# Weights laid out by the host slot by slot: a 1 MB load as 128 runs of 8 KB instead of 512 of 2 KB

## The chip, the cores and the metric

The kernel runs on one core of one Trainium2 chip. The metric is the time of the whole program on the device in microseconds (us). Three runs of the kernel before gave 2315.74, 2316.72 and 2320.39 us; the median is 2316.72 us.

## What is computed

One inference step of a decoder trunk of two layers, all in float32, for 256 tokens of a prompt and 8 sequences of 8 tokens (T = 320 tokens, D = 1024 features). Cut to what matters here:

```python
mod = silu(c) @ w_ada[layer] + b_ada[layer]              # conditioning, 6 pieces of D
h = rmsnorm(x) * (1 + sc_m) + sh_m
out = gated_deltanet_and_hgrn2(h @ ab_w_in) @ ab_w_out   # layer 0
out = mamba2_ssd(h @ ssd_w_in) @ ssd_w_out               # layer 1
x = x + g_m * out
h = rmsnorm(x) * (1 + sc_f) + sh_f
scores = sigmoid(h @ router_w)                           # 16 experts, group-limited top 2
y = sum over experts e: (silu(h @ gate[e]) * (h @ up[e]) * combine[e]) @ down[e]
x = x + g_f * y
```

The weights (w_ada, the mixers' projections, 16 experts of gate, up and down for each layer) are read once. They make up most of the 390 MB that the DMA engines move.

## The kernel before, in words

The program is written engine by engine, with semaphores between the engines; nothing is scheduled by a compiler, and each engine runs its instructions in the order of the code. Activations lie feature by partition: x and h hold 8 blocks of 128 features, each 320 tokens wide (`DK * T` columns).

**The ring of slots.** Weights stream through a ring of 8 slots (`SLOTS`) at the end of the tile `pool`. A slot is 2048 float32 per partition (`SLOT`), 1 MB over 128 partitions. SyncE (SP) issues one DMA for each slot in `load` (L368), and from the ninth load on it first waits until TensorE (PE) has freed the slot that is 8 loads back (`weights_used`). PE takes the slots in the same order (`next_slot`). So a load can be at most 8 slots ahead of PE. At two points per layer SP also waits for something else: `ring_opens`, because the slots' memory is used by the mixer's state work in between, and `mixer_done` before the output projection's weights.

**What a slot holds.** For w_ada, ab_w_in, ssd_w_in and the output projections: 4 blocks of 128 rows by 512 columns (`BANK`), cut from a matrix with 1024, 4104, 5152 or 6144 columns. `load_square` walks over such squares. For an expert: gate and up take 2 slots each (4 blocks of 128 rows by 512), down takes 2 (2 blocks of 128 rows by 1024). In the slot a partition holds the rows k*128+p of the blocks k side by side. In memory these rows are apart, so that each partition's part of a load is read in 4 pieces of 2 KB (2 pieces of 4 KB for down).

**The other transfers.** c_t, x, the router and two narrow tails (`ab_tail`, `dt_tail`) are loaded once at the start by SP, in pieces of one row of one block each: 36 B for c_t, 1280 B for x, 64 B, 32 B and 128 B for the router and the tails. Three DMA queues are in use: q1 carries what SP issues (weights, and the experts' token rows from x_rows), q10 what ScalarE (ACT) issues (the experts' outputs to y_rows), q0 what GpSimd (POOL) issues. POOL scatters the tokens' rows to `x_rows` in DRAM before the experts (10 indirect DMAs of 64 rows of 4 KB, `exchange`, L490), and gathers them back from `y_rows` after the last expert (10 gathers, L497). It also stores the states and, at the end, y from h (L472).

**Order around the experts.** PE's order is: conditioning, token turning, then gate, up and down of 16 experts. After the last expert PE still multiplies three groups of w_ada for the next layer (`COND_BACK`), and SP goes on to load for the next layer while POOL gathers. VectorE (DVE) waits for all 10 gathers (L1962) before it combines them. The final norm, and in layer 0 all of layer 1, comes behind that.

Of the kernel before, what the change touches and what calls it, by code (L numbers as in the profile page):

```python
# [25 lines left out]
P = 128  # L26
D = 1024
DK = D // P
PROMPT = 256
SEQS, SEQ_LEN = 8, 8  # L30
T = PROMPT + SEQS * SEQ_LEN
# [3 lines left out]
MODS = 1 + SEQS  # L35
TAPS = 4
PAD = TAPS - 1
# [16 lines left out]

E = 16
# [4 lines left out]
SLOT = 2048  # L60
SLOTS = 8
BANKS = 4
BANK = 512
# [6 lines left out]
COND_MIXED = ([(0, 8), (0, 9)], [(1, 8), (1, 9)])  # L70
# [72 lines left out]
def trunk_program(nc, a, out):  # L143
    with ExitStack() as ctx:
        def sb(name, cols, parts=P):
            return ctx.enter_context(nc.sbuf_tensor(name, [parts, cols], F32))
# [23 lines left out]
        def K(name, parts=P):  # L170
            at, n = CONST[name]
            return const[0:parts, at:at + n]
# [10 lines left out]
        after = K("after", C)  # L183
# [11 lines left out]
        def slot(n):  # L195
            at = RING + (n % SLOTS) * SLOT
            return pool[:, at:at + SLOT]
# [40 lines left out]
        k = Plan((0, ab_free), (ab_lo_end, pool_cols))  # L238
# [52 lines left out]
        o = Plan((0, MOD1_AT - 2100))  # L291
# [9 lines left out]
        cond_in = sem("cond_in")  # L301
        x_in = sem("x_in")
        tails_in = sem("tails_in")
# [5 lines left out]
        weights_in = [sem(f"weights_in{i}") for i in range(SLOTS)]  # L309
# [37 lines left out]
        left_weights_in = by_layer("left_weights_in")  # L347
# [10 lines left out]
        @block.sync  # L358
        def _(sp):
            n = Count()  # L360

            def load(src):

                i = n.n.get(id(weights_used), 0)
                if i >= SLOTS:
                    sp.wait_ge(weights_used, n.at(weights_used, 1 - SLOTS))
                n.up(weights_used)
                sp.dma_start(slot(i).rearrange("p (k n) -> p k n", n=src.shape[-1]), src) \  # L368
                    .then_inc(weights_in[i % SLOTS], 16)

            def load_cond(groups):
                for layer, g_ in groups:
                    load_square(a["w_ada"][layer], [g_ * BANK], DK)

            def load_square(w, cols, nk):

                wk = w.rearrange("(k p) n -> p k n", p=P)
                for c0 in cols:
                    for k0 in range(0, nk, 4):
                        load(wk[:, k0:k0 + 4, c0:c0 + BANK])  # L380

            def experts(layer):
                wg, wu, wd = a["moe_w_gate"][layer], a["moe_w_up"][layer], a["moe_w_down"][layer]

                def gate_up(e):
                    for w in (wg, wu):
                        wk = w[bass.ds(e, 1)].rearrange("o (k p) n -> p (o k) n", p=P)
                        for k0 in (0, 4):
                            load(wk[:, k0:k0 + 4, :])

                def down(e):
                    wk = wd[bass.ds(e, 1)].rearrange("o (k p) n -> p (o k) n", p=P)
                    for k0 in (0, 2):
                        load(wk[:, k0:k0 + 2, :])
# [12 lines left out]
                gate_up(1)  # L407
                down(0)
                with sp.Fori(0, TURNS) as i:
                    with n.repeat(i, TURNS, {weights_used: 6 * EXPERTS_A_TURN, xe_turned: EXPERTS_A_TURN}):  # L410
                        for j in range(EXPERTS_A_TURN):
                            e = i * EXPERTS_A_TURN + (2 + j)
                            tokens(e, j % 2)
                            gate_up(e)
                            down(i * EXPERTS_A_TURN + (1 + j))
                for e in range(2 + TURNS * EXPERTS_A_TURN, E):
                    tokens(e, e % 2)
                    gate_up(e)
                    down(e - 1)
                down(E - 1)  # L420
                n.up(xe_turned, 2)
                load_cond(COND_BACK[layer])
                sp.wait_ge(overflow_known, layer + 1)
                with sp.If(sp.value_load(overflow[0:1, layer:layer + 1], min_val=0, max_val=1) > 0):
                    with sp.Fori(0, E) as e:

                        sp.wait_ge(left_weights_free[layer], e + 1)
                        for i, w in enumerate((wg, wg, wu, wu, wd, wd)):
                            wk = w[bass.ds(e, 1)].rearrange("o (k p) n -> p (o k) n", p=P)
                            nk = wk.shape[1] // 2  # L430
                            sp.dma_start(slot(i).rearrange("p (k n) -> p k n", k=nk), wk[:, i % 2 * nk:(i % 2 + 1) * nk, :]) \
                                .then_inc(left_weights_in[layer], 16)
                    sp.wait_ge(left_weights_free[layer], E + 1)

            sp.dma_start(cs[:, :].rearrange("p (k n) -> p k n", k=DK), a["c_t"].rearrange("(k p) n -> p k n", p=P)).then_inc(cond_in, 16)
            load_cond(COND_FIRST[0][:1])
            for dst, src in ((const, a["consts"]), (small, a["small"])):
                sp.dma_start(dst[:, :], src).then_inc(consts_in, 16)
            load_cond(COND_FIRST[0][1:])
            sp.dma_start(x[:, :].rearrange("p (k n) -> p k n", k=DK), a["x_t"].rearrange("(k p) n -> p k n", p=P)).then_inc(x_in, 16)  # L440
            for dst, src, k_ in ((router, a["router_w"], DK), (ab_tail, a["ab_w_in"][0][:, AB_TAIL_AT:AB_TAIL_AT + AB_TAIL], DK),
                                 (dt_tail, a["ssd_w_in"][0][:, SSD_IN - SH:SSD_IN], DK)):
                sp.dma_start(dst[:, :].rearrange("p (k n) -> p k n", k=k_), src.rearrange("(k p) n -> p k n", p=P)).then_inc(tails_in, 16)
            load_cond(COND_NORM[0])
            load_square(a["ab_w_in"][0], [0, 512, 1024, 1536] + [AB_TAIL_AT + AB_TAIL + BANK * i for i in range(4)], DK)
            for layer, w_out, nk in ((0, a["ab_w_out"][0], DK), (1, a["ssd_w_out"][0], SX)):
                if layer == 1:
                    load_cond(COND_NORM[1])
                    load_square(a["ssd_w_in"][0], [BANK * i for i in range(4, 10)] + [BANK * i for i in range(4)], DK)

                sp.wait_ge(ring_opens, layer + 1)
                if layer == 0:
                    load_cond(COND_MIXED[0][:1])
                    load_square(a["w_ada"][0][0:BANK], [COND_MIXED[0][1][1] * BANK], DK // 2)
                    sp.wait_ge(mixer_done, 1)
                    load_square(a["w_ada"][0][BANK:D], [COND_MIXED[0][1][1] * BANK], DK // 2)
                else:
                    load_cond(COND_MIXED[1])
                    sp.wait_ge(mixer_done, 2)
                load_square(w_out, (0, BANK), nk)  # L460
                experts(layer)


# [1 line left out]
        def _(pool_eng):  # L465
            n = Count()

            def store(dst, src):

                pool_eng.wait_ge(out_ready, n.up(out_ready))  # L470
                n.up(stored, 16)
                pool_eng.dma_start(dst, src).then_inc(stored, 16)  # L472
# [61 lines left out]
                               SSS[q % 2].rearrange("p (b n) -> p b n", b=SEQS)).then_inc(stored_state[q % 2], 16)  # L534
            store(out["ssd_p"], ST)
            exchange(1)
            store(out["y"].rearrange("(k p) n -> p k n", p=P), h[:, :].rearrange("p (k n) -> p k n", k=DK))
            pool_eng.wait_ge(stored, n.at(stored))
            for i in range(2):
                pool_eng.wait_ge(stored_state[i], 16 * SG // 2)  # L540
# [1493 lines left out]

_WEIGHTS = ("w_ada", "ab_w_in", "ab_w_out", "ssd_w_in", "ssd_w_out", "moe_w_gate", "moe_w_up", "moe_w_down")


def _constants():  # L2040
# [100 lines left out]
```

## Time and profile before

| | |
|---|---|
| median of three runs | 2316.72 us |
| span of the profiled execution (its own time) | 2319.4 us |
| PE busy | 1974.0 us, 85% |
| DVE, ACT, POOL busy | 600.3, 302.9, 53.9 us |
| moved by DMA | 390.01 MB, mean 168 GB/s |
| packets | 162097, of them 161376 under 8 KB |

The profiled execution is 2.7 us (0.1%) longer than the median of the runs. "Share" of a queue or of the DMA is the time that its packets took, divided by the time of 16 DMA engines; it can go slightly above 1 since packets overlap. "PEclk" is TensorE's granted clock as a share of 2.4 GHz. The queues q8 and q14 fetch instructions and play no part.

### The profile page before, as it was taken

The page shows a single profiled execution, that of the slowest core. Times are in us where ns is not written, and L with a number is a line of the kernel's source. Part 1 is how long each engine was busy: PE and PEld are TensorE (multiplying, and loading weights), DVE is VectorE, ACT ScalarE, POOL GpSimd, SP SyncE. Part 2 cuts the span into 40 slices and gives each one's busy share as a digit, 9 for nine tenths or more (in the row PEclk, how much of TensorE's full clock was granted, in tenths as well). Part 3 has the DMA queues.
Part 4 walks back from the last instruction along what each step waited for, and adds up shares of the span by engine and source line. Part 5 has one row for each costly group of instructions (what it writes and reads, how often), then busy time and mean ns, then how long its engine had stood idle before and what let it go on. Part 6 is the DMA issues. An engine that isn't in the chain of part 4 may idle for free.

```text
span 2319.4 us, 19065 instructions
## 1 busy us (share of the span) xinstructions
PE 1974.0 (85%) x7290; PEld 1146.4 (49%) x7290; DVE 600.3 (26%) x1226; ACT 302.9 (13%) x538; POOL 53.9 (2%) x68
## 2 busy tenths in 40 slices
PE   7999578758889999999689989999979599999972
PEld 2566378757453444444246655556636344444431
DVE  0230533374230000000234214575620300000004
ACT  1121201021011111111012210110000111111110
POOL 0000000000001000000100000000000100000001
PEclk9999655565889999999889985555589799999995
DMA  9880100010838888888823220220074188888842
GB/s 333 244 244 1 45 1 1 5 73 5 290 109 298 291 301 309 289 311 291 245 87 132 79 69 4 73 73 36 15 257 145 56 310 308 287 308 298 296 151 56
DMA packets 162097, 390.01 MB, mean 168 GB/s; under 512 B 10848, under 2 KB 12000, under 8 KB 161376
## 3 DMA queue, kind: packets, MB, share of 16 engines
q1 hardware_dynamic: 145776, 321.13, 40.7%
q0 software_dynamic: 11632, 50.98, 6.4%
q10 hardware_dynamic: 4608, 16.78, 1.8%
q8 instruction: 56, 0.92, 0.2%
q14 instruction: 25, 0.20, 0.0%
HBM read 339.87 MB, written 48.99 MB: 168 GB/s over the span
## 4 chain that ended last, share of the span: by engine, by line
PE 77%; DVE 9%; issue 6%; ACT 3%; DMA 3%; POOL 1%; DVEq 0%; SPq 0%; ACTq 0%; POOLq 0%
PE bank L944 29%; PE bank L587 18%; PE bank L657 5%; PE bank L612 4%; PE bank L892 2%; PE bank L897 2%; PE bank L868 2%; PE bank L887 1%; PE bank L636 1%; PE bank L730 1%; PE bank L884 1%; PE bank L628 1%; PE bank L697 1%; PE bank L936 1%; ACT pool L1296 1%
## 5 line engine op out<-in xcount | busy, mean ns | idle before, releaser
L944 PE MATMUL bank<-pool 128*128 128x512 f32 x1536 | 684.1, 598 | 35.1 <-PE bank L944 12.3
L944 PEld LDWEIGHTS bank<-pool 128*128 128x128 f32 x1536 | 285.6, 191 | 391.9 <-issue 385.8
L587 PE MATMUL bank<-h,pool 128*128 128x320 f32 x1280 | 354.2, 438 | 5.2 <-PE bank L587 5.2
L587 PEld LDWEIGHTS bank<-h,pool 128*128 128x128 f32 x1280 | 244.4, 192 | 113.6 <-issue 16.7
L612 PE MATMUL bank<-pool,cs 128*9 128x512 f32 x384 | 175.9, 612 | 14.3 <-DMA small<-small_in 12.0
L1935 DVE COPY pool<-bank 128x512 f32<-128x512 f32 x32 | 22.1, 691 | 506.1 <-PE bank L966 506.1
L657 PE MATMUL bank<-pool 64*64 64x64 f32 (+2 forms) x920 | 118.0, 327 | 22.2 <-DVE pool L1582 16.9
L657 PEld LDWEIGHTS bank<-pool 64*64 64x64 f32 (+2 forms) x920 | 114.7, 238 | 27.6 <-DVE pool L1582 18.3
L612 PEld LDWEIGHTS bank<-pool,cs 128*9 128x9 f32 x384 | 33.9, 93 | 145.1 <-issue 132.5
L1941 DVE TENSOR_TENSOR pool<-bank,pool 128x512 f32<-128x512 f32 x32 | 22.1, 691 | 244.7 <-PE bank L944 244.7
L587 PE MATMUL bank<-pool 128*128 128x320 f32 x256 | 71.3, 441 | 8.0 <-DMA pool<-ssd_w_out_in 7.6
L1296 ACT ACTIVATE pool<-bank 128x512 f32<-128x512 f32 x64 | 34.8, 594 | 274.1 <-PE bank L936 274.1
L892 PEld LDWEIGHTS bank<-pool 128*128 128x128 f32 x256 | 55.8, 330 | 23.7 <-issue 23.7
L1313 ACT ACTIVATE pool<-bank 128x512 f32<-128x512 f32 x64 | 38.2, 597 | 220.2 <-PE bank L944 220.2
L936 PE MATMUL bank<-const,pool 128*128 128x128 f32 x256 | 35.1, 281 | 35.5 <-DMA pool<-x_rows 25.2
L587 PEld LDWEIGHTS bank<-pool 128*128 128x128 f32 x256 | 49.5, 194 | 29.3 <-issue 9.9
L1465 DVE SCALAR_TENSOR_TENSOR pool<-pool,small 128x344 f32<-128x344 f32 x108 | 62.3, 576 | 3.8
L936 PEld LDWEIGHTS bank<-const,pool 128*128 128x128 f32 x256 | 28.1, 143 | 59.8 <-issue 34.4
L892 PE MATMUL bank<-pool 128*128 128x8 f32 x256 | 57.3, 362 | 0.0
L897 PE MATMUL bank<-pool 64*128 64x512 f32 x64 | 56.1, 1067 | 0.0
L628 PE MATMUL bank<-h,const 128*128 128x320 f32 x80 | 31.2, 559 | 27.3 <-ACT h L1098 25.2
L1303 ACT ACTIVATE pool<-bank 128x512 f32<-128x512 f32 x32 | 19.1, 598 | 230.9 <-PE bank L944 230.9
(334 smaller groups left out, 1526.7 us busy)
## 6 DMA issues: line engine op xcount, KB each, us to landing
pool<-moe_w_gate_in SPq DMA_DIRECT2D x64, 1024.0 KB, 7.7
pool<-moe_w_up_in SPq DMA_DIRECT2D x64, 1024.0 KB, 7.0
pool<-moe_w_down_in SPq DMA_DIRECT2D x64, 1024.0 KB, 5.1
pool<-w_ada_in SPq DMA_DIRECT2D x48, 1024.0 KB, 8.7
pool<-ssd_w_in_in SPq DMA_DIRECT2D x20, 1024.0 KB, 5.6
pool<-ab_w_in_in SPq DMA_DIRECT2D x16, 1024.0 KB, 12.1
pool<-x_rows SPq DMA_DIRECT2D x32, 512.0 KB, 5.7
y_rows<-pool ACTq DMA_DIRECT2D x32, 512.0 KB, 7.3
```

Source lines behind the costliest of these rows:

```text
L587: mm = pe.matmul(b[:, 0:T], ws[kk // 4][:, kk % 4, mt * P:(mt + 1) * P], rhs[:, kk * T:(kk + 1) * T], start=(kk == 0), stop=(kk == nk - 1))
L612: mm = pe.matmul(b[0:MODS, :], cs[:, (k0 + kk) * MODS:(k0 + kk + 1) * MODS], w[:, kk, :], start=(k0 + kk == 0), stop=(k0 + kk == DK - 1))
L628: mm = pe.matmul(b[:, 0:T], ones, h[:, kk * T:(kk + 1) * T], start=(kk == 0), stop=(kk == DK - 1))
L657: mm = pe.matmul(b[0:parts, (i - i0) * width:(i - i0 + 1) * width], lhs(i), rhs(i), start=True, stop=True)
L868: pe.matmul(b[0:C, 0:T], SEL[:, (gi * SHPG + hh) * C:(gi * SHPG + hh + 1) * C], G, start=True, stop=True).then_inc(dve_full, 1)
L892: mm = pe.matmul(reads[:, o:o + SEQ_LEN], states[:, s_ * BANK + j * P:s_ * BANK + (j + 1) * P], Cf[:, PROMPT + s_ * SEQ_LEN:PROMPT + (s_ + ...
L897: pe.matmul(b[:, :], BM[:, s_ * P:(s_ + 1) * P], XEND[:, PC * BANK:CHUNKS * BANK], start=True, stop=True).then_inc(dve_full, 1)
L936: mm = pe.transpose(b[:, (kk - k0) * P:(kk - k0 + 1) * P], XE[q][:, kk * P:(kk + 1) * P], ident)
L944: mm = pe.matmul(b[:, :], lhs[:, kk * CAP:(kk + 1) * CAP], ws[kk // per][:, kk % per, col:col + BANK], start=(kk == 0), stop=(kk == nk - 1))
L1296: act.activation(XT[q][:, i * BANK:(i + 1) * BANK], b[:, :], ACT.Copy).then_inc(act_free, 1)
L1313: act.activation(YE[q][:, i * BANK:(i + 1) * BANK], b[:, :], ACT.Copy).then_inc(act_free, 1)
L1465: ins = stt(cv, up[:, j:j + CVW], w[:, f * TAPS + j:f * TAPS + j + 1], cv, ALU.mult, ALU.add)
```

## The change

The host lays out every weight matrix slot by slot (`_slots`), so that the 2048 values which a partition takes into a slot lie side by side in DRAM, and the 128 partitions of a load follow each other. A load is then 128 runs of 8 KB instead of 512 of 2 KB (or 256 of 4 KB). c_t, x, the router and both tails are laid out likewise (`_rows`), one run per partition: 288 B, 10 KB, 512 B, 256 B and 1 KB. y is stored as h lies, 10 KB per partition, and turned on the host. All instructions of all engines are the same and stand in the same order as before; only the source patterns of the DMAs differ (and the destination's for y), and line numbers past 368 are smaller by some. What each slot holds, and so the computation, is the same.

```diff
-                sp.dma_start(slot(i).rearrange("p (k n) -> p k n", n=src.shape[-1]), src) \
-                    .then_inc(weights_in[i % SLOTS], 16)
+                sp.dma_start(slot(i), src).then_inc(weights_in[i % SLOTS], 16)
...
-            def load_square(w, cols, nk):
-
-                wk = w.rearrange("(k p) n -> p k n", p=P)
-                for c0 in cols:
-                    for k0 in range(0, nk, 4):
-                        load(wk[:, k0:k0 + 4, c0:c0 + BANK])
+            def load_square(w, groups, parts=None):
+                for g_ in groups:
+                    for k0 in parts or range(w.shape[1]):
+                        load(w[g_, k0])
...
                 def gate_up(e):
                     for w in (wg, wu):
-                        wk = w[bass.ds(e, 1)].rearrange("o (k p) n -> p (o k) n", p=P)
-                        for k0 in (0, 4):
-                            load(wk[:, k0:k0 + 4, :])
+                        for k0 in range(2):
+                            load(w[bass.ds(e, 1), k0].rearrange("o p n -> p (o n)"))
...
-            sp.dma_start(cs[:, :].rearrange("p (k n) -> p k n", k=DK), a["c_t"].rearrange("(k p) n -> p k n", p=P)).then_inc(cond_in, 16)
+            sp.dma_start(cs[:, :], a["c_t"]).then_inc(cond_in, 16)
...
-            sp.dma_start(x[:, :].rearrange("p (k n) -> p k n", k=DK), a["x_t"].rearrange("(k p) n -> p k n", p=P)).then_inc(x_in, 16)
+            sp.dma_start(x[:, :], a["x_t"]).then_inc(x_in, 16)
...
-            store(out["y"].rearrange("(k p) n -> p k n", p=P), h[:, :].rearrange("p (k n) -> p k n", k=DK))
+            store(out["y"], h[:, :])
...
+def _rows(w):
+
+    return np.asarray(w).reshape(-1, P, w.shape[-1]).transpose(1, 0, 2).reshape(P, -1)
+
+
+def _slots(w, width):
+
+    w = np.asarray(w)
+    k = SLOT // width
+    w = w.reshape(-1, w.shape[-2] // (k * P), k, P, w.shape[-1] // width, width)
+    return w.transpose(0, 4, 1, 3, 2, 5).reshape(w.shape[0], w.shape[4], w.shape[1], P, SLOT)
```

## Rows read from the trace of the kernel before

**Rows 1.** The page: busy time by engine.

```profile
PE 1974.0 (85%) x7290; PEld 1146.4 (49%) x7290; DVE 600.3 (26%) x1226; ACT 302.9 (13%) x538; POOL 53.9 (2%) x68
```

**Rows 2.** PE's waits: line, what ended them, us in total, times, longest.

```profile
PE bank L936 <- DMA pool<-x_rows: 25.2, 2, 23.9
...
PE bank L587 <- DMA pool<-ssd_w_out_in: 7.6, 1, 7.6
```

**Rows 3.** DVE's wait for the gathers, same columns.

```profile
DVE pool L1962 <- DMA pool<-y_rows,pool: 35.7, 2, 27.1
```

**Rows 4.** Two pieces of the chain that ended last: start us, us, what.

```profile
763.50 7.12 PE bank L944 x16
...
787.86 7.12 PE bank L944 x16
```

**Rows 5.** Landing times of the w_ada loads, one tile's view.

```profile
DMA to landing us min/median/max: 5.0/8.7/18.4
```

**Rows 6.** The chain at the start: start us, us, what.

```profile
2.96 8.99 DMA small<-small_in
...
11.99 9.56 PE bank L612 x16
```

**Rows 7.** DMA packets, 1.9 to 4 us; a window (last columns: PEclk, DMA share, GB/s).

```profile
DMA packets 1139, 0.27 MB, mean 129 GB/s; under 512 B 1024, under 2 KB 1024, under 8 KB 1139
...
2.00:4.00 2.00, 0.00 (x0) 0.00 (x0) 0.00 (x0) 0.30 (x2) 1.03 (x2) 1.00 0.99 134
```

**Rows 8.** The chain before layer 1's output projection.

```profile
1704.47 11.80 DMA pool<-ssd_w_out_in
...
1716.51 36.60 PE bank L587 x128
```

**Rows 9.** SP's queue there, and windows 1704 to 1716 (columns as in rows 7).

```profile
1702.96 12.60 SPq L368 DMA_DIRECT2D pool<-ssd_w_out_in  x8
...
1704.00:1705.00 1.00, 1.00 (x3) 0.18 (x2) 0.00 (x0) 0.00 (x0) 0.00 (x0) 1.00 0.88 66
...
1710.00:1716.00 6.00, 0.00 (x0) 0.00 (x0) 0.00 (x0) 0.00 (x0) 0.00 (x0) 0.51 1.05 387
```

**Rows 10.** DMA, 1700 to 1702.3 us, the store ssd_p_out in 8 KB packets.

```profile
q0 software_dynamic: 112, 0.92, 96.0%
```

**Rows 11.** The chain at the end of layer 0's experts.

```profile
1113.57 7.39 DMA y_rows<-pool
...
1132.57 12.61 DMA pool<-y_rows,pool
```

**Rows 12.** DMA queues, 1133 to 1144 us: packets, MB, share of 16 engines.

```profile
q0 software_dynamic: 511, 1.65, 62.2%
q1 hardware_dynamic: 536, 1.07, 41.2%
```

**Rows 13.** The same for 1121 to 1151 us, and for 2266 to 2270 us (layer 1).

```profile
q1 hardware_dynamic: 3111, 6.18, 65.8%
q0 software_dynamic: 800, 2.62, 37.1%
...
q0 software_dynamic: 249, 0.82, 100.8%
```

**Rows 14.** Landing of the stores to y_rows (tile's view); a window behind layer 0's last.

```profile
DMA to landing us min/median/max: 2.6/7.2/40.5
...
1116.00:1117.00 1.00, 1.00 (x3) 0.18 (x2) 0.00 (x0) 0.00 (x0) 0.00 (x0) 1.00 0.56 88
```

**Rows 15.** The chain at the scatter of layer 0, and DMA queues 699 to 709 us.

```profile
709.06 6.19 DMA x_rows<-pool
...
q1 hardware_dynamic: 1024, 2.03, 62.1%
q0 software_dynamic: 421, 1.42, 34.9%
```

**Rows 16.** DMA landing of the store of y, median us.

```profile
y_out<-h POOLq DMA_DIRECT2D x1, 1280.0 KB, 5.3
```

More of the change, by code:

```diff
@@ L367, in load @@
                 n.up(weights_used)
-                sp.dma_start(slot(i).rearrange("p (k n) -> p k n", n=src.shape[-1]), src) \
-                    .then_inc(weights_in[i % SLOTS], 16)
+                sp.dma_start(slot(i), src).then_inc(weights_in[i % SLOTS], 16)
             def load_cond(groups):
                 for layer, g_ in groups:
-                    load_square(a["w_ada"][layer], [g_ * BANK], DK)
-            def load_square(w, cols, nk):
-                wk = w.rearrange("(k p) n -> p k n", p=P)
-                for c0 in cols:
-                    for k0 in range(0, nk, 4):
-                        load(wk[:, k0:k0 + 4, c0:c0 + BANK])
+                    load_square(a["w_ada"][layer], [g_])
+            def load_square(w, groups, parts=None):
+                for g_ in groups:
+                    for k0 in parts or range(w.shape[1]):
+                        load(w[g_, k0])
             def experts(layer):
@@ L386, in gate_up @@
                     for w in (wg, wu):
-                        wk = w[bass.ds(e, 1)].rearrange("o (k p) n -> p (o k) n", p=P)
-                        for k0 in (0, 4):
-                            load(wk[:, k0:k0 + 4, :])
+                        for k0 in range(2):
+                            load(w[bass.ds(e, 1), k0].rearrange("o p n -> p (o n)"))
                 def down(e):
-                    wk = wd[bass.ds(e, 1)].rearrange("o (k p) n -> p (o k) n", p=P)
-                    for k0 in (0, 2):
-                        load(wk[:, k0:k0 + 2, :])
+                    for k0 in range(2):
+                        load(wd[bass.ds(e, 1), k0].rearrange("o p n -> p (o n)"))
                 def tokens(e, b, reuse=True):
@@ L428, in experts @@
                         for i, w in enumerate((wg, wg, wu, wu, wd, wd)):
[L429 to L432, printed above, removed]
+                            sp.dma_start(slot(i), w[bass.ds(e, 1), i % 2].rearrange("o p n -> p (o n)")).then_inc(left_weights_in[layer], 16)
                     sp.wait_ge(left_weights_free[layer], E + 1)
-            sp.dma_start(cs[:, :].rearrange("p (k n) -> p k n", k=DK), a["c_t"].rearrange("(k p) n -> p k n", p=P)).then_inc(cond_in, 16)
+            sp.dma_start(cs[:, :], a["c_t"]).then_inc(cond_in, 16)
             load_cond(COND_FIRST[0][:1])
@@ L439, in _ @@
             load_cond(COND_FIRST[0][1:])
-            sp.dma_start(x[:, :].rearrange("p (k n) -> p k n", k=DK), a["x_t"].rearrange("(k p) n -> p k n", p=P)).then_inc(x_in, 16)
-            for dst, src, k_ in ((router, a["router_w"], DK), (ab_tail, a["ab_w_in"][0][:, AB_TAIL_AT:AB_TAIL_AT + AB_TAIL], DK),
-                                 (dt_tail, a["ssd_w_in"][0][:, SSD_IN - SH:SSD_IN], DK)):
-                sp.dma_start(dst[:, :].rearrange("p (k n) -> p k n", k=k_), src.rearrange("(k p) n -> p k n", p=P)).then_inc(tails_in, 16)
+            sp.dma_start(x[:, :], a["x_t"]).then_inc(x_in, 16)
+            for dst, src in ((router, a["router_w"]), (ab_tail, a["ab_tail"]), (dt_tail, a["dt_tail"])):
+                sp.dma_start(dst[:, :], src).then_inc(tails_in, 16)
             load_cond(COND_NORM[0])
-            load_square(a["ab_w_in"][0], [0, 512, 1024, 1536] + [AB_TAIL_AT + AB_TAIL + BANK * i for i in range(4)], DK)
-            for layer, w_out, nk in ((0, a["ab_w_out"][0], DK), (1, a["ssd_w_out"][0], SX)):
+            load_square(a["ab_w_in"], range(8))
+            for layer, w_out in ((0, a["ab_w_out"]), (1, a["ssd_w_out"])):
                 if layer == 1:
                     load_cond(COND_NORM[1])
-                    load_square(a["ssd_w_in"][0], [BANK * i for i in range(4, 10)] + [BANK * i for i in range(4)], DK)
+                    load_square(a["ssd_w_in"], [*range(4, 10), *range(4)])
                 sp.wait_ge(ring_opens, layer + 1)
@@ L453, in _ @@
                     load_cond(COND_MIXED[0][:1])
-                    load_square(a["w_ada"][0][0:BANK], [COND_MIXED[0][1][1] * BANK], DK // 2)
+                    load_square(a["w_ada"][0], [COND_MIXED[0][1][1]], (0,))
                     sp.wait_ge(mixer_done, 1)
-                    load_square(a["w_ada"][0][BANK:D], [COND_MIXED[0][1][1] * BANK], DK // 2)
+                    load_square(a["w_ada"][0], [COND_MIXED[0][1][1]], (1,))
                 else:
@@ L459, in _ @@
                     sp.wait_ge(mixer_done, 2)
-                load_square(w_out, (0, BANK), nk)
+                load_square(w_out, range(2))
                 experts(layer)
@@ L2033, in _ @@
             normalise(None)
-_WEIGHTS = ("w_ada", "ab_w_in", "ab_w_out", "ssd_w_in", "ssd_w_out", "moe_w_gate", "moe_w_up", "moe_w_down")
+def _rows(w):
[5 more added lines that the diff above has]
+    return w.transpose(0, 4, 1, 3, 2, 5).reshape(w.shape[0], w.shape[4], w.shape[1], P, SLOT)
 def _constants():
@@ L2108 @@
         "consts": consts, "levels": levels, "small": _small(v),
-        "x_t": np.concatenate([v["x_prompt"].reshape(-1, D), v["x_sample"].reshape(-1, D)]).T,
-        "c_t": np.concatenate([v["c_prompt"], v["c_sample"]]).T,
-        "router_w": v["router_w"],
+        "x_t": _rows(np.concatenate([v["x_prompt"].reshape(-1, D), v["x_sample"].reshape(-1, D)]).T),
+        "c_t": _rows(np.concatenate([v["c_prompt"], v["c_sample"]]).T),
+        "router_w": _rows(v["router_w"]),
         "gdn_conv_t": conv_t(v["state_gdn_conv"]), "ssd_conv_t": conv_t(v["state_ssd_conv"]),
@@ L2116 @@
     }
-    arrays |= {name: v[name] for name in _WEIGHTS}
+    ab, ssd = v["ab_w_in"][0], v["ssd_w_in"][0]
+    after = AB_TAIL_AT + AB_TAIL
+    arrays |= {
+        "ab_tail": _rows(ab[:, AB_TAIL_AT:after]), "dt_tail": _rows(ssd[:, SSD_IN - SH:]),
+        "ab_w_in": _slots(np.concatenate([ab[:, :AB_TAIL_AT], ab[:, after:]], 1), BANK)[0],
+        "ssd_w_in": _slots(ssd[:, :SSD_IN - SH], BANK)[0],
+        "ab_w_out": _slots(v["ab_w_out"], BANK)[0], "ssd_w_out": _slots(v["ssd_w_out"], BANK)[0],
+        "w_ada": _slots(v["w_ada"], BANK),
+        "moe_w_gate": _slots(v["moe_w_gate"], BANK).reshape(2, E, 2, P, SLOT),
+        "moe_w_up": _slots(v["moe_w_up"], BANK).reshape(2, E, 2, P, SLOT),
+        "moe_w_down": _slots(v["moe_w_down"], D).reshape(2, E, 2, P, SLOT),
+    }
     arrays = {name: np.ascontiguousarray(x) for name, x in arrays.items()}
-    shapes = {"y": (D, T), "gdn_p": (P, HEADS * P), "gdn_s": (P, SEQS * HEADS * P), "gdn_conv": (P, AB_CONV * MODS * PAD),
+    shapes = {"y": (P, DK * T), "gdn_p": (P, HEADS * P), "gdn_s": (P, SEQS * HEADS * P), "gdn_conv": (P, AB_CONV * MODS * PAD),
               "hgrn_p": (P, HEADS * P), "hgrn_s": (P, SEQS * HEADS * P), "ssd_p": (P, SH * C), "ssd_s": (P, SEQS, SH * C),
@@ L2132, in conv_out @@
         return m[:, 0:1], m[:, 1:]
-    y = r["y"].T
+    y = r["y"].reshape(P, DK, T).transpose(2, 1, 0).reshape(T, D)
     gc, sc_ = conv_out(r["gdn_conv"]), conv_out(r["ssd_conv"])
```

## The prediction, on record before the changed kernel ran

> **What bounds the kernel now.** I read the busy times first. TensorE is busy 1974.0 of 2319.4 us [rows 1], so a change to DMA alone can gain only where PE, or the work that PE waits for, stands waiting for a transfer. The list of waits says where that is. PE waited for DMA at the start, for x_rows (25.2 us in both layers, 23.9 of them in layer 1) and 7.6 us for ssd_w_out [rows 2, 6]. DVE waited 35.7 us for the gathers from y_rows, in two places [rows 3]. The weights of the experts are in neither list. Two pieces of the chain show why: one expert takes 787.86 - 763.50 = 24.4 us for its 6 slots [rows 4], 4.06 us a slot. A load is issued when its slot comes free, and PE comes to it 7 slots later, after 28 us. The slowest w_ada load landed in 18.4 us, half of them in 8.7 us [rows 5]. So a faster load of an expert's weights buys nothing; it only lands earlier in a slot that PE reaches later. All instructions are the same, in the same order. The change is therefore worth what it is worth at four places on the chain, each a few us: the start, ssd_w_out, and the exchange of tokens on both sides of layer 0's experts.
>
> **The rate with longer pieces.** Weights in 2 KB pieces, with q1 alone, ran at 387 GB/s over 6 us [rows 9]; I use 390, that is 2048 x 16 / 390 = 84 ns for a piece on each of 16 engines. For loads in 8 KB pieces there is no row. The nearest is the store ssd_p_out: 0.92 MB in 8 KB packets took 96.0% of 16 engines in 2.3 us [rows 10], so 0.92 / (2.3 x 0.96) = 417 GB/s of full share, where the 2 KB loads give 387 / 1.05 = 369. The ratio, 1.13, would give 440. Bounds: 390 (no gain) to 440. I take 424, an estimate between them, since 16 packets on one engine then take 309 ns each against 4 x 84 = 336. The Trainium skill (DMA: Bandwidth & Descriptors, Specifications) says that transfers from 512 B up reach line rate. By it 2 KB pieces lose nothing already, and both terms of rate below would be zero; the ratio in rows 9 and 10 speaks against it, though one of them is a store.
>
> **Start, -1.3 us.** PE waits for `small`, which lands 8.99 us after its issue, at 11.95 [rows 6]. Ahead of it in the queue stand c_t and two slots of w_ada, 2.10 MB. Rate: 2.10 / 0.390 = 5.4 us become 2.10 / 0.424 = 4.95, -0.4. Small pieces: from 1.9 to 4 us the engines were nearly fully busy, but with 1139 packets of which 1024 were under 512 B (c_t's rows of 36 B), and moved 0.27 MB [rows 7]; at full rate that takes 0.7 us. c_t now comes in 128 pieces. I take -0.9 of the 1.4 us, since the first packets' latency stays. Bounds: 0 to -1.8. The conditioning behind is not held by DMA, so what is gained here stays gained. x, router and tails also get cheaper, and nobody waits for them: PE's and DVE's lists hold no wait on them.
>
> **ssd_w_out, -1.2 us.** The output projection of layer 1 needs all four slots of its first group at once. The loads are issued at 1702.96 and the PE starts at 1716.51 [rows 8, 9]: 4.19 MB / 0.390 = 10.75 us plus the latency. With 424: 9.9, so -0.86. The first us after the issue has share 0.88 at 66 GB/s [rows 9]: packets that wait. A quarter as many pieces to set up may cut some of it; I take -0.35. Bounds: 0 to -1.8. If PE is then no longer late, nothing else is: it stood 7.6 us [rows 2].
>
> **Last store of layer 0, -0.5 us.** The gathers wait for y_rows, which lands 7.39 us after its issue [rows 11], where the quickest of all such stores took 2.6 us [rows 14]. Within that lies a us in which all queues moved 88 GB/s at share 0.56 [rows 14]: engines with too few pieces to work on. That may shrink. Against it, q10's 8 pieces of 4 KB per engine meet q1's pieces, of 309 ns instead of 84 each: up to 8 x 0.225 = +1.8. Bounds: -3.0 to +1.8.
>
> **The gathers of layer 0, +3.5 us.** This is the term that decides. The last gather lands 12.61 us after its issue, at 1145.2 [rows 11], because q1 is loading the next layer's weights at the same time. From 1133 to 1144 us q0 had 511 packets (1.65 MB, 150 GB/s) and q1 536 packets (1.07 MB, 97 GB/s) [rows 12]: one for one, whatever their size. Gathers are slow for the engines: alone, in layer 1, 0.82 MB took 4 us at share 1.01, 206 GB/s or 4.85 us per MB [rows 13]. Loads cost 1/0.390 = 2.56 us per MB. The sum fits: 1.65 x 4.85 + 1.07 x 2.56 = 10.7 of 11 us. Now let one packet of q1 be 8 KB: a pair takes 4.1 KB x 4.85 = 19.9 ns and 8.2 KB / 0.424 = 19.3 ns, so the gathers get 4.1 / 39.2 = 104 GB/s in place of 150 (the same sum for before gives 163), and the loads 209. q1 then runs ahead and q0 finishes last. The end is bounded by the total: from 1121 to 1151 us q1 moved 6.18 MB and q0 2.62 MB [rows 13]; 6.18 / 0.424 + 2.62 x 4.85 = 27.3 us against 28.5 by the same sum before, so all is done by some 1149.6. The gathers thus end between 1144.7 (turns by bytes, and q1's share cheaper) and 1149.6. I take 1148.7, +3.5, on the side to which the count of one for one points. DVE, PE's turning, and the norm hang on it one for one. PE's next weights are long there.
>
> **The scatter of layer 0, +0.5 us.** From 699 to 709 us q1 and q0 share the engines, but 1024 to 421 packets [rows 15], so q0 did not lack turns only. Its last scatter lands after 6.19 us [rows 15], and x_rows' load waits for it, of which PE loses 1.3 us (25.2 - 23.9). Later turns may cost up to 2 us, the cheaper 2.03 MB of q1 give back 0.4. Bounds: -0.4 to +2.
>
> **Nothing at the end.** y lands 5.3 us after its issue [rows 16], for 1.31 MB: at 390 that is 3.4 us and latency. 0 to -0.2. Layer 1's gathers and scatter have no q1 traffic beside them; their 27 and 24 us stay.
>
> **Sum.** -1.3 - 1.2 - 0.5 + 3.5 + 0.5 = +1.0 us. The profiled execution is 2.7 us over the median; the terms are too small for that to scale them. 2316.7 + 1.0 = 2317.7 us.
>
> **Rivals.** (1) The gathers lose nothing, since an engine shares its time by bytes, or an 8 KB run goes out in turns of 4 KB. For it: the scatter's window shows no one for one [rows 15]. Then -1.3 - 1.2 - 0.5, and -0.5 and -0.4 at the exchanges: -3.9, 2312.8 us. The Trainium skill (DMA: Bandwidth & Descriptors, Queues, rings and completion order) has an engine change queues only at packet borders, a packet being several descriptors; rows 12 agree with turns, but show them piece for piece. (2) The waiting in the first us of a load and around the store goes altogether: -1.8 - 1.8 - 3.0, exchanges 0: -6.6, 2310.1 us. For it: share 0.56 at 88 GB/s; against: latency that no length of piece changes. (3) Slower: long packets of q1 hold up every other queue, at full price at all three places: gathers +4.4, store +1.8, scatter +2.0, less 2.5 for start and ssd_w_out: +5.7, 2322.4 us. It decides from a loss of 7.1 us on, and needs each bound at once that hangs on turns; the total of rows 13 caps the largest. (4) The change doesn't do what it says: 8 KB runs run no faster than 2 KB. Then only small pieces and first latencies gain (-0.9 - 0.35), and nothing is lost: 2315.5 us.
>
> **How the numbers follow.** About 0.2% (4.6 us) is what a measurement of this kernel can tell from no change: its three runs spread that far. Chances: forecast 0.42, (1) 0.26, (2) 0.11, (3) 0.11, (4) 0.10. Faster means under 2312.1: all of (2) and a third of (1), 0.20. Slower means over 2321.3: (3) and a little of the forecast, 0.13. Same: 0.67. The range reaches to (2) and to (3): 2310 to 2322.5 us. The forecast's own is 2314.5 to 2320.5.
>
> **What the profile after would show.** Weight loads alone at 415 GB/s or more, and 128 packets each; PE starting at 10.7 us; PE's wait on ssd_w_out near 6.4 us; the experts unchanged at 24.4 us each; in the stretch of the gathers one q1 packet for one of q0 but 8 KB long, and the last gather landing some 16 us after its issue. If the gathers end where they did, rival (1) holds. I would be wrong outright if 8 KB runs, all in one 1 MB stretch, were slower than 2 KB ones, or if PE came to wait for an expert's weights, of which the trace shows no sign.

## The result, and the profile after

| | before | after |
|---|---|---|
| median, six runs of each side by side | 2316.32 us | 2324.37 us |
| lowest to highest | 2314.71 to 2320.39 us | 2320.95 to 2324.93 us |
| ratio of the times, with its 95% interval | | 1.0027 (1.0014 to 1.0039) |
| span of the profiled execution | 2319.4 us | 2322.8 us |

The kernel became 8.05 us slower by the medians, 0.35%; the ratio of 1.0027 makes it 6.3 us, with an interval of 3.2 to 9.0. The forecast was 2317.7 us with a range of 2310 to 2322.5 us; it was wrong, and slower had a chance of 0.13.

The page of the kernel after, its span, packets and q1's line:

```profile
span 2322.8 us, 19065 instructions
DMA packets 63281, 390.01 MB, mean 168 GB/s; under 512 B 7008, under 2 KB 7392, under 8 KB 25440
q1 hardware_dynamic: 47088, 321.13, 37.7%
```

The list of waits of the kernel after (engine, what waited, what it waited for: us in total, times, longest):

```profile
PE bank L927 <- DMA pool<-x_rows: 26.4, 2, 23.8
...
PE bank L603 <- DMA small<-small_in: 11.0, 1, 11.0
...
PE bank L578 <- DMA pool<-ssd_w_out_in: 6.7, 1, 6.7
...
DVE pool L1953 <- DMA pool<-y_rows,pool: 44.1, 2, 27.0
```

Against [rows 2, 3, 6]: the start and ssd_w_out each wait 0.9 us less, as wanted. DVE waits 44.1 us for the gathers instead of 35.7. Its longest wait, in layer 1, stayed at 27 us, so the whole increase is in layer 0. The chain of the kernel after (start in us, length, what), to be held against [rows 6, 8, 11, 15]:

```profile
2.61 8.39 DMA small<-small_in
...
705.11 5.42 DMA x_rows<-pool
...
1110.84 7.94 DMA y_rows<-pool
...
1130.38 21.80 DMA pool<-y_rows,pool
...
1708.52 11.04 DMA pool<-ssd_w_out_in
...
1719.81 36.92 PE bank L578 x128
```

One row of this carries the result: the last gather of layer 0 lands 21.80 us after its issue, where it took 12.61 us [rows 11]. The experts did not change, as the same chain shows; from row to row of the two blocks of 16 it is 785.00 - 760.39 = 24.61 us, against 24.4 [rows 4]:

```profile
760.39 7.12 PE bank L935 x16
...
785.00 7.12 PE bank L935 x16
```

The DMA queues from 1130 to 1140 us in the kernel after (packets, MB, share of 16 engines), against [rows 12]:

```profile
DMA packets 501, 2.72 MB, mean 272 GB/s; under 512 B 70, under 2 KB 70, under 8 KB 269
q1 hardware_dynamic: 253, 1.90, 72.1%
q0 software_dynamic: 248, 0.82, 31.4%
```

The counts are still one to one, but q1's packet is four times as long. The gathers run at 82 GB/s instead of 150, and q1 at 190 instead of 97. The counts include short packets, here 70 of the 501. Of the long ones there are, by the bytes, 1.90 MB / 8192 B = 232 on q1 and 0.82 MB / 4096 B = 200 on q0; in [rows 12] they are 522 and 403. So it is the packets of all lengths that come out equal in number; of the long pieces q1 gets 1.2 to 1.3 for one of the gathers'.

The same kernel before, profiled once more (e8_before_again), had a span of 2314.0 us, 5.4 us less than the profile that the forecast was made from, with the gathers and waits of before. Part of what differs is how long PE takes for equal instructions. The chain of the first profile of before from 84 to 111 us:

```profile
84.01 7.48 PE bank L636 x80
91.49 19.49 PE bank L587 x64
```

and of the second:

```profile
12.37 8.40 PE bank L612 x16
...
82.97 5.42 PE bank L636 x80
88.39 20.05 PE bank L587 x64
```

PE's first 16 matmuls begin at 12.37 us here and take 8.40 us, where they began at 11.99 and took 9.56 us [rows 6]; the 80 of L636 take 5.42 instead of 7.48 us; so layer 0's projection begins 3.1 us sooner, though `small` landed 0.4 us later. For the 80 the granted clock differs. The windows around them in the first profile and in the second (PEclk is the third value from the end):

```profile
84.00:91.00 7.00, 7.00 (x78) 7.00 (x78) 0.51 (x3) 0.00 (x0) 0.00 (x0) 0.60 0.99 289
...
83.00:88.00 5.00, 5.00 (x78) 5.00 (x79) 0.51 (x3) 0.00 (x0) 0.00 (x0) 0.88 0.98 244
```

Both windows hold 78 matmuls; they ran at 0.60 of 2.4 GHz on the mean in the first and at 0.88 in the second. For the 16 at the start the clock was 1.00 in both, and their difference stays open. So two single profiles can be compared stretch by stretch, not by their ends; sizes below are those of a stretch, and sums go by medians.

### The profile page after: what moved, and what is told of

Read it like the earlier page. It is cut to its first block, busy times and chain, and to the rows that moved or that the text cites. A ratio compares the mean times of both kernels' runs of the same rounds, so it can differ in the third digit from the quotient of the medians.

```text
span 2322.8 us, 19065 instructions
## 1 busy us (share of the span) xinstructions
PE 1968.7 (85%) x7290; PEld 1143.4 (49%) x7290; DVE 600.7 (26%) x1226; ACT 303.3 (13%) x538; POOL 53.4 (2%) x68
## 4 chain that ended last, share of the span: by engine, by line
PE 77%; DVE 9%; issue 6%; DMA 3%; ACT 3%; POOL 1%; DVEq 0%; SPq 0%; ACTq 0%; POOLq 0%
PE bank L935 29%; PE bank L578 18%; PE bank L648 5%; PE bank L603 4%; PE bank L883 2%; PE bank L888 2%; PE bank L859 2%; PE bank L878 1%; PE bank L721 1%; PE bank L875 1%; PE bank L627 1%; PE bank L619 1%; PE bank L927 1%; PE bank L688 1%; DMA pool<-y_rows,pool 1%
## 5 line engine op out<-in xcount | busy, mean ns | idle before, releaser
L935 PE MATMUL bank<-pool 128*128 128x512 f32 x1536 | 684.6, 599 | 35.2 <-PE bank L935 12.4
L1287 ACT ACTIVATE pool<-bank 128x512 f32<-128x512 f32 x64 | 34.9, 595 | 276.3 <-PE bank L927 276.3
L1304 ACT ACTIVATE pool<-bank 128x512 f32<-128x512 f32 x64 | 38.2, 597 | 220.4 <-PE bank L935 220.4
L578 PEld LDWEIGHTS bank<-pool 128*128 128x128 f32 x256 | 49.8, 195 | 28.5 <-issue 9.2
L619 PE MATMUL bank<-h,const 128*128 128x320 f32 x80 | 32.4, 576 | 27.3 <-ACT h L1089 25.2
L998 PE MATMUL bank<-const,pool 64*128 64x64 f32 x80 | 11.1, 317 | 51.8 <-DVEq L1384 47.9
```

What stands on the lines that cost most here:

```text
L578: mm = pe.matmul(b[:, 0:T], ws[kk // 4][:, kk % 4, mt * P:(mt + 1) * P], rhs[:, kk * T:(kk + 1) * T], start=(kk == 0), stop=(kk == nk - 1))
L619: mm = pe.matmul(b[:, 0:T], ones, h[:, kk * T:(kk + 1) * T], start=(kk == 0), stop=(kk == DK - 1))
L935: mm = pe.matmul(b[:, :], lhs[:, kk * CAP:(kk + 1) * CAP], ws[kk // per][:, kk % per, col:col + BANK], start=(kk == 0), stop=(kk == nk - 1))
L1287: act.activation(XT[q][:, i * BANK:(i + 1) * BANK], b[:, :], ACT.Copy).then_inc(act_free, 1)
L1304: act.activation(YE[q][:, i * BANK:(i + 1) * BANK], b[:, :], ACT.Copy).then_inc(act_free, 1)
```

## The experiments

Each ratio is that of a run to the kernel before, measured beside it; the medians of before were 2316.87, 2316.12 and 2317.8 us in the three groups of experiments. Profiles are of one execution each.

My theory after the result: q1 and q0 get equal numbers of packets through, whatever their lengths, so q1's long pieces take the gathers' time. Rivals: the order in which the weights now lie in DRAM makes the loads dearer for the gathers (layout); the cost comes from all pieces together, not from the twenty slots of ssd_w_in, four of which are loaded beside the gathers; the 8 us lie elsewhere, in the small tensors or the new y.

### e1_ssd_in_2k: short pieces in ssd_w_in alone

The host puts 256 B of gap after each 2 KB of a slot of ssd_w_in, so the pieces cannot be merged; all else is as in the kernel after.

```diff
+    w = w.reshape(w.shape[:-1] + (SLOT // piece, piece))
+    return np.concatenate([w, np.zeros(w.shape[:-1] + (GAP,), np.float32)], -1)
...
-        "ssd_w_in": _slots(ssd[:, :SSD_IN - SH], BANK)[0],
+        "ssd_w_in": _pieces(_slots(ssd[:, :SSD_IN - SH], BANK)[0], 512),
```

> The changed kernel, but the weights of layer 1's input projection are laid out in pieces of 2 KB with 256 B between them, so that the four loads that run beside layer 0's gathers come in 2 KB packets again; all others stay at 8 KB. Theory A (one packet of q1 goes out for one packet of the gathers, and beside them both cost about 4.2 us per MB, so that the size of q1's packets sets the gathers' rate: 82 GB/s at 8 KB, 150 at 2 KB): the last gather lands some 13 us after its issue in place of 21.8, and the time falls by 7 to 9 us against the changed kernel, to about 2316 or a little below the kernel before. Theory B (the gathers are late since the loads are issued earlier or the slot order in memory disturbs the rows that the gathers read): the landing stays at 20 us or more and the time at 2324.

Measured: 2318.67 us, median of 12; ratio to before 1.001 (0.9999 to 1.002). The last gather took 12.67 us. The chain:

```profile
1133.74 12.67 DMA pool<-y_rows,pool
```

and the queues from 1133 to 1142 us:

```profile
q0 software_dynamic: 409, 1.35, 63.0%
q1 hardware_dynamic: 415, 0.82, 40.6%
```

The gathers are again as fast as before, with twenty slots of one matrix changed, four of them loaded in this stretch. Against the kernel after the time fell by 5.7 us by the medians (3.9 by the ratios), less than the 7 to 9 that were expected; against the kernel before 1.8 us are left, which is at the edge of what the interval tells from nothing. So the loss of the stretch lies in the loads of ssd_w_in beside the gathers, and with it most of the loss in time.

### e3_all_2k: slot by slot in DRAM, but all weights in 2 KB pieces

The same gap in every weight. The order in DRAM is that of the kernel after, the length that of before.

```diff
-        "ab_w_in": _slots(np.concatenate([ab[:, :AB_TAIL_AT], ab[:, after:]], 1), BANK)[0],
+        "ab_w_in": _pieces(_slots(np.concatenate([ab[:, :AB_TAIL_AT], ab[:, after:]], 1), BANK)[0], 512),
...
-        "moe_w_down": _slots(v["moe_w_down"], D).reshape(2, E, 2, P, SLOT),
+        "moe_w_down": _pieces(_slots(v["moe_w_down"], D).reshape(2, E, 2, P, SLOT), 512),
```

> The changed kernel with every weight still slot by slot, but in pieces of 2 KB with 256 B between them (512 packets a load, as before; the experts' down weights too, which were 4 KB before). Theory A (size of packet alone matters): the gathers are back at 12 to 13 us, loads alone at 390 GB/s, ssd_w_out waits 7.6 us again, and only the start keeps what c_t in few pieces gave (0.5 us or so): 2315 to 2317. Theory B (the layout itself, near rows for a load, is what slows the gathers): landing 20 us or more and 2322 or above.

Measured: 2314.43 us, median of 12; ratio 0.9992 (0.998 to 1.0003). The last gather took 13.06 us, ssd_w_out's wait was 7.8 us, the start's 11.8 us. The layout rival falls: the same layout with short pieces costs nothing. The gain at ssd_w_out goes too. At the start 11.8 us is nearer to the 11.9 to 12.4 us of the kernels with the old layout than to the 11.0 to 11.2 us with 8 KB pieces, though c_t is laid anew here, and e5_small_only, below, had 11.4: of the start, a part came from the length.

### e6_ssd_in_4k: the length between

```diff
-        "ssd_w_in": _slots(ssd[:, :SSD_IN - SH], BANK)[0],
+        "ssd_w_in": _pieces(_slots(ssd[:, :SSD_IN - SH], BANK)[0], 1024),
```

> The changed kernel with only layer 1's input projection in pieces of 4 KB. Theory A (packet for packet, and beside the gathers equal cost per byte): the gathers get half of the engines' time, some 120 GB/s, between 82 at 8 KB and 150 at 2 KB; the last gather lands after 15 to 17 us. Theory B (the engine cuts or groups pieces to a size of its own): the landing equals that of 2 KB (12.7) or of 8 KB (21.8).

Measured: 2319.98 us in a single run, the last gather 16.90 us, DVE's wait 39.1 us. The chain, and the queues from 1133 to 1142 us:

```profile
1128.65 16.90 DMA pool<-y_rows,pool
```

```profile
q1 hardware_dynamic: 326, 1.27, 54.8%
q0 software_dynamic: 332, 1.10, 48.9%
```

2, 4 and 8 KB give 12.67, 16.90 and 21.80 us, and counts of q0 to q1 of 409 to 415, 332 to 326 and 248 to 253: one for one each time, the short packets included. The landing of 15 to 17 us and the 120 GB/s for the gathers (measured 1.10 MB in 9 us, 122) were as expected, and an engine that cuts pieces to a size of its own is ruled out.

### e8_before_again: the kernel before once more

No edit.

> The kernel before once more, for a second profile: its first profile was of an execution some 4 us above its median, and the profiles of other kernels stand 3 us apart from it in stretches where TensorE's clock fell at another moment (the scalars and the first block of layer 0's projection, 84 to 95 us). If that is chance from run to run, this profile differs from the first there too, with the same landing of the gathers (12 to 13 us).

Measured: 2315.75 us, span 2314.0 us. Last gather 12.65 us, y_rows store 6.94 us, scatter 5.77 us, start 12.4 us, ssd_w_out 7.9 us. Against the first profile each term moves by 0.5 us at most without any edit, beside 5.4 us in the whole.

### e2_hold: the next layer's loads wait until the gathers have landed

Long pieces everywhere, but no q1 traffic of ssd_w_in beside the gathers.

```diff
                 if layer == 1:
                     load_cond(COND_NORM[1])
+                    sp.wait_ge(gathered, 16 * 2 * CHUNKS)
                     load_square(a["ssd_w_in"], [*range(4, 10), *range(4)])
```

> The changed kernel with one wait added: SyncE issues the loads of layer 1's input projection only when layer 0's gathers have landed. Theory A: with little of q1 beside them the last gather lands after 5 to 7 us (4.8 in layer 1), 15 us earlier than in the changed kernel; the held loads land 10 us behind it, long before TensorE needs them some 45 us later. Time about 2309. A rival: the held loads come late and PE waits for them at the start of layer 1's projection, or something else ends last at 1145 us; then the time falls by less than 10 us.

Measured: 2311.46 us, median of 12; ratio 0.9977 (0.9968 to 0.9987). The last gather landed in 6.66 us. Against the kernel after that is 12.9 us by the medians and 11.6 us by the ratios (the two were not run side by side), for 15.1 us less in that landing. It was expected at 2309. PE did not come to wait for ssd_w_in.

### e4_before_hold: the same wait in the kernel before

> The kernel before with the same wait for the gathers added ahead of layer 1's input projection. Theory A: the last gather lands after 5 to 7 us in place of 12.6, 6 to 7 us earlier: about 2309.5 against 2316.3. Beside the changed kernel with the wait this shows what the long packets give when the gathers are out of their way: by my terms 2.5 us or so at the start and at ssd_w_out. If the changed kernel with the wait is not faster than this one, the long packets give nothing.

Measured: 2312.84 us, median of 12; ratio 0.9981 (0.9969 to 0.9993); the last gather 8.07 us. The kernel before too lost time there: 4.0 us, where 7 were expected. The loads beside the gathers thus cost some 4 us in 2 KB pieces and 12 to 13 us in 8 KB pieces.

### e5_small_only: only c_t, x, the router, the tails and y laid anew

```diff
-            sp.dma_start(cs[:, :].rearrange("p (k n) -> p k n", k=DK), a["c_t"].rearrange("(k p) n -> p k n", p=P)).then_inc(cond_in, 16)
+            sp.dma_start(cs[:, :], a["c_t"]).then_inc(cond_in, 16)
...
-            store(out["y"].rearrange("(k p) n -> p k n", p=P), h[:, :].rearrange("p (k n) -> p k n", k=DK))
+            store(out["y"], h[:, :])
```

> The kernel before with the small part of the change alone: c_t, x, the router, the tails and y in one run per partition, all weights in 2 and 4 KB pieces as before. By my term for c_t (0.9 us at most; the changed kernel's PE started 0.95 us earlier in all, of which the rate of two slots of weights is 0.4): PE starts 0.3 to 0.9 us earlier, the rest is not on the chain, and the time is the same as before within what can be told.

Measured: 2316.47 us, median of 10; ratio 0.9995 (0.9983 to 1.0008). PE's wait at the start was 11.4 us (12.0 and 12.4 in the two profiles of before), the last gather 12.50 us. y landed in 4.7 us, as in the kernel after, instead of 5.3. This part gives 0.6 to 1.0 us at the start, and nothing that the medians can tell.

### e9_hold_both and e10_before_hold_both: the scatter freed as well

Over the edit of e2_hold (e10: of e4_before_hold), the first expert's up weights are issued behind its token rows, so q1 carries none of them beside the scatter of each layer.

```diff
-                gate_up(0)
+                gate_up(0, (wg,))
                 sp.wait_ge(scattered, 16 * 2 * CHUNKS * (layer + 1))
                 tokens(0, 0, False)
+                gate_up(0, (wu,))
                 tokens(1, 1, False)
```

> The changed kernel with the wait for the gathers ahead of layer 1's input projection, and in addition the up weights of each layer's first expert issued behind the load of the first token rows, so that they no longer run beside the scatter. Theory A (q1's packets also delay the scatter, which landed after 5.4 to 7.9 us beside 8 KB packets and 4.55 us in layer 1 with none): the last scatter lands after some 4.6 us, the first expert starts 1 to 3 us earlier than in the run with the wait alone, about 2309.5. Rival: the up weights land too late for PE, which waits at the first expert's up; then nothing is gained or some us are lost.

> The kernel before with both edits of order (the wait for the gathers, the first expert's up weights behind the first token rows). With q1 out of the way of gathers and scatter in both layouts, what is left between this and the changed kernel with both is the gain of long packets alone: by my terms 2 us at the start and at ssd_w_out. So about 2311.5. If both come out equal, the long packets give nothing that a run can tell.

Measured: e9 2305.48 us, median of 9, ratio 0.9957 (0.9946 to 0.9968); e10 2311.03 us, median of 9, 0.9972 (0.9958 to 0.9986). The last scatter takes 4.53 us (e9) and 4.47 us (e10), at either length, where with q1 at work beside the scatters it took 5.42 to 7.92 us in four profiles with 8 KB pieces and 5.26 to 6.52 us in five with 2 KB. Expected were 2309.5 and 2311.5 us. e9 lies 6.0 us under e2_hold, while its last scatter landed 3.4 us sooner than there; the rest is open.

### e11_hold_earlier and e12_before_hold_earlier: the wait also ahead of the last w_ada loads

Over the edits of e9_hold_both (e12: of e10_before_hold_both) the wait moves up:

```diff
                 if layer == 1:
-                    load_cond(COND_NORM[1])
                     sp.wait_ge(gathered, 16 * 2 * CHUNKS)
+                    load_cond(COND_NORM[1])
                     load_square(a["ssd_w_in"], [*range(4, 10), *range(4)])
```

> The changed kernel with both edits of order, and the wait for the gathers moved ahead of the last four w_ada loads as well (groups 6 and 7 of layer 1, which TensorE needs first 40 us later). Theory A (q1 beside the last store to y_rows costs it 3 to 4 us: it lands after 7.5 us here and after 3.4 in layer 1 with the issue of the gathers in it): the last store lands after 5 us or less, and the time falls by 1 to 3 us against the run with both edits (2305.5), to about 2303.5. Rival: the eight loads behind the gathers land too late for the conditioning of layer 1, and PE waits there.

> The kernel before with the same three edits of order. The long packets' own gain, with q1 out of the way: by the traces some 2 us (start 0.9, ssd_w_out 0.9), while the two runs with both edits lay 5.5 us apart. If the layouts differ by about 2 us here, the rest of the 5.5 was spread between runs; if by 5 again, there is a gain of the long packets that I have not found. Expected 2307 to 2309.

Measured: e11 2307.11 us, median of 5, ratio 0.995 (0.9932 to 0.9968); e12 2307.81 us, median of 6, 0.9955 (0.9939 to 0.9972). Expected were about 2303.5 us, and 2307 to 2309. The waits of e11:

```profile
DVE pool L1955 <- DMA pool<-y_rows,pool: 26.8, 1, 26.8
```

DVE waits for gathers once only, in layer 1. The instructions on y_rows in e11 from 1095 to 1125 us say why:

```profile
L1308 ACTq DMA_DIRECT2D y_rows<-pool x2: 348/350/353, 1100.0 to 1109.2; - x2
...
DMA to landing us min/median/max: 2.6/5.6/8.5
```

The same two stores in e9:

```profile
DMA to landing us min/median/max: 7.5/7.7/7.9
```

With q1 quiet, the last store lands in 2.6 us instead of 7.5, and so it does in 2.6 us in e12, with 2 KB pieces; POOL issues the last gather at 1123.4 us instead of 1128.3. The theory held for the landing, but the gain does not reach the time: the chain then runs over PE's conditioning,

```profile
1131.13 0.38 PE bank L594 x4
...
1131.55 0.42 PE bank L594 x4
...
1132.34 0.76 DVE pool L1955
```

and DVE starts only 2.5 us sooner than in e9 (1134.84 us).

Both versions beat the kernel before by some 0.5%. Between e9 and e11, and between e11 and e12, nothing can be told from these runs: e9 and e10, measured together, lay 5.5 us apart, and e11 and e12 0.7 us.

## Why the prediction was wrong, step by step

**What bounds the kernel: right.** PE never waits for an expert's weights, one expert takes 24.6 us, and what the change moved in DMA lies at the places named.

**Start, -1.3 us: right.** The wait is 11.0 us against 12.0 and 12.4, -0.9 to -1.4 us. e5_small_only, which has only the small tensors laid anew, had 11.4: by it more than half of the gain is theirs, as I had split it, though e3_all_2k, with the same small tensors, had 11.8. "Weight loads at 415 GB/s or more" held; the windows of the kernel after give 417 GB/s in the last column, against 387 in [rows 9]:

```profile
1709.00:1716.00 7.00, 3.82 (x16) 1.09 (x13) 0.62 (x3) 0.59 (x1) 0.00 (x0) 0.86 0.99 417
```

**ssd_w_out, -1.2 us: right in this run, not in every one.** 7.6 and 7.9 us became 6.7. With all weights in 2 KB pieces it was 7.8. In the other profiles with these weights in 8 KB pieces the wait was 6.5 to 6.7 us in e2, e6 and e11, but 7.7 in e1 and 8.0 in e9, as long as with 2 KB (7.4 to 7.9 in seven profiles). Why two missed the gain stays open.

**Last store of layer 0, -0.5 us: wrong in sign, small.** It landed in 7.94 us, against 7.39 and 6.94. In all profiles with w_ada loads beside it, it took 7.5 to 7.9 us with long pieces and 6.8 to 7.5 with short. The emptier us that I wanted to gain did fill up: in [rows 14] it lies 2.4 to 3.4 us behind the store's issue at 1113.57, with share 0.56 and 88 GB/s; the same stretch behind the issue at 1110.84 falls in the kernel after into

```profile
1113.00:1114.00 1.00, 1.00 (x4) 0.27 (x3) 0.00 (x0) 0.00 (x0) 0.00 (x0) 1.00 0.99 262
...
1114.00:1115.00 1.00, 1.00 (x4) 0.18 (x2) 0.00 (x0) 0.00 (x0) 0.00 (x0) 1.00 0.91 238
```

The store gained nothing by it. That q1's long pieces hold the store's own back by as much is my reading; no run separates the two.

**Scatter of layer 0, +0.5 us: not told from zero.** 5.42 us, against 6.19 and 5.77. Long pieces gave 5.42 to 7.92, short ones 5.26 to 6.52, so chance between executions weighs at least as much as the length. In the kernel after q1 moves nothing from 705 us, when the last scatter is issued, to 711, and in the kernel before nothing from 709 to 714; so what delays it is, as I read it, the scatters ahead of it on q0, which q1 had held up.

**The gathers of layer 0, +3.5 us with a bound of +4.4: this step failed.** It was +9.2 us. The mechanism was the one I had named, one packet for one, but I mis-sized the term in two ways: the price of a q1 piece beside the gathers, and the time by which all must be done.

First the price of a pair. I took a q1 piece beside the gathers at the price that it has alone, 309 ns on one engine. That price was right for a piece alone: from 1709 to 1716 us the kernel after has

```profile
q1 hardware_dynamic: 388, 2.92, 99.0%
```

which is 2.92 MB / 8192 B = 356 long pieces, and 0.990 x 16 x 7 / 356 = 0.311 us for each. Beside the gathers it shows 72.1% of 16 engines for 10 us over 232 long pieces: 0.721 x 160 / 232 = 0.497 us, 60% more. [Rows 12] already said so. From their shares, gathers cost 0.622 x 11 / 1.65 = 4.15 us per MB, and loads 0.412 x 11 / 1.07 = 4.24, not 2.56. I had seen only that 4.85 and 2.56 add up to the window as well, which any two prices on that line do, and had passed over that the same sum gave 163 GB/s for the gathers of before, where 150 were measured. By the shares, a pair is 4.1 KB x 4.15 + 8.2 KB x 4.24 = 17.0 + 34.8 = 51.8 ns over 16 engines, and the gathers get 4.1 KB / 51.8 ns = 79 GB/s. Measured: 82. I had forecast 104. That 79 comes so near is in part luck: in the kernel after the shares give less, 3.83 us per MB for gathers and 3.79 for loads, and a gather's piece met 1.16 long pieces of q1, not one; the two errors cancel.

Second the bound. I said that all would be done by 1149.6, since q1's and q0's work together has a fixed length. It has not, for the same reason: q1's 6.32 MB took 52.9% of the 40 us from 1117 to 1157 us, 3.35 us per MB, where I had 2.36. Both queues' shares there add up to 32.2 us of all engines, against 30.9 us in the 30 us of [rows 13] by the same sum; I had forecast 27.3 against 28.5. And the end is not evenly spread. The DMA row of that stretch in the kernel after, one digit for each us:

```profile
DMA  9999998999999999999899989999999621000000
GB/s 447 422 426 451 397 303 164 193 213 274 299 315 213 213 270 258 307 311 262 217 324 238 315 262 234 315 303 254 299 242 184 90 45 25 0 0 0 0 0 0
```

In the last 3 us the share is 0.6, 0.2 and 0.1: the engines are partly idle while the gathers are worked off. From 1148 to 1151 us q1 has 3 packets, and q0

```profile
q0 software_dynamic: 54, 0.16, 34.5%
```

In the kernel before, the loads came last (1245 packets of q1 and 4 of q0 from 1144 to 1151 us), so such a tail was q1's and cost nothing; now it is the gathers' own. That it costs some 2 us is read from this row alone; no run took it away by itself.

The Trainium skill (DMA: Bandwidth & Descriptors, Queues, rings and completion order) lets an engine turn between its queues packet by packet, a packet being several descriptors. The runs here agree with turns and show equal numbers of the profile's packets, long and short, at 2, 4 and 8 KB; how many go out in one turn, which I called piece for piece, equal numbers cannot tell.

**Nothing at the end: small, and too small.** y landed in 4.7 us instead of 5.3, where I had allowed 0.2; from its issue to the end of the span it is 10.4 us instead of 10.7.

**The sum.** Term by term, from the second profile of before: start -1.4, store +1.0, gathers +9.15, scatter -0.35, ssd_w_out -1.2, end -0.3 make +6.9 us; the spans differ by 8.8 us, the medians by 8.05 us, and the ratio gives 6.3 us. Forecast were +1.0 us. The rest of 1 to 2 us lies within what one execution differs from another.

**The rivals.** (1), the gathers lose nothing, is refuted. (3), long packets holding up every other queue, had the sign, but needed a loss of 7.1 us over three places; one place alone gave 9.2, and the scatter nothing. Its price was capped by the false bound. (4) fell by 417 GB/s. Rival (2) had its gains half right: 1.4 and 1.2 us at start and ssd_w_out, nothing at the store.

**What the long pieces are worth without this cost.** By the stretches about 2 us (start and ssd_w_out, where the latter came). By the medians of the three pairs with equal edits of order, e2 and e4 1.4 us, e9 and e10 5.5 us, e11 and e12 0.7 us: each time the long pieces are ahead, but the size stays open.

## What to carry to other kernels

Before making a transfer's pieces longer, look who else is on the DMA engines in that stretch and who waits for it: here the other queue got one packet through for each, and pieces four times as long took its rate from 150 to 82 GB/s. Take prices from the shares in a stretch where both run: here a long piece cost 60% more beside the gathers than alone. And a load that nobody awaits for tens of us is better held back until the awaited transfer has landed: here one wait gave 4 us before this change and 12 to 13 us after it.

## What the runs showed of the hardware

- Two busy queues get equal numbers of packets through, short ones included, whatever the length of q1's: 409 to 415 at 2 KB, 332 to 326 at 4 KB, 248 to 253 at 8 KB.
- An 8 KB piece beside indirect gathers took an engine 0.497 us, against 0.311 us alone.
- With q1 quiet, the last store of layer 0 to y_rows landed in 2.6 us at either length of piece, instead of 6.8 to 7.9, and the last scatter in 4.5 us at either length of piece.
- Weight loads alone ran at 417 GB/s in 8 KB pieces and 387 GB/s in 2 KB pieces (388 with the new layout in 2 KB pieces, e3_all_2k from 1705 to 1711 us).
- Two executions of one unchanged kernel differed by 5.4 us, more than any single term that was forecast. 2.1 us of it is one group of 80 matmuls, in 7.48 us at a granted clock of 0.60 and in 5.42 us at 0.88.
